# TensorE's program aligned at the guarded expert blocks, and table entries loaded early on TensorE and ScalarE

### What is the reference?

```python
def hierarchical_moe(h, w_rg, b_rg, w_re, b_re, w_gate, w_up, w_down):
    ...
    y = jnp.zeros_like(t)
    for e in range(N_EXPERTS):
        he = jax.nn.silu(t @ w_gate[e]) * (t @ w_up[e])
        y = y + combine[:, e:e + 1] * (he @ w_down[e])
    return y.reshape(B, S, D)

def grouped_moe(h, router_w, router_b, w_gate, w_up, w_down):
    ...
    for e in range(N_EXPERTS_2):
        hidden = jax.nn.silu(t @ w_gate[e]) * (t @ w_up[e])
        out = out + combine[:, e:e + 1] * (hidden @ w_down[e]).astype(jnp.float32)
```

### What was edited?

TensorE and ScalarE load the table entries of a pair (two counts, and the number of blocks before it) into registers at an early point of the pair, and the second expert's number is worked out by an addition.

```diff
+FETCH = 256
...
@@ TensorE, pair
                         ins.then_inc(S("gate_sum"), 1)
+                if first:
+                    pe.wait_ge(S("table"), L + 1)
+                blocks = [pe.value_load(TBL[0:1, L, 0, bass.ds(2 * p + a, 1)], min_val=0, max_val=3) for a in range(2)]
+                before = pe.value_load(TBL[0:1, L, 1, bass.ds(2 * p, 1)], min_val=1, max_val=48)
                 if k == 0:
...
                 down_half(banks[0], 1, wd)
+                pe.addr_align(FETCH, max_nops=0)
                 for a in range(2):
-                    more(p, k, a, wg[a], wu[a], wd[a], final)
+                    more(p, k, a, blocks[a], before if a == 0 else before + blocks[0], wg[a], wu[a], wd[a], final)
...
-            def more(p, k, a, wg, wu, wd, final):
+            def more(p, k, a, nb, b1, wg, wu, wd, final):
-                e = 2 * p + a
-                nb = pe.value_load(TBL[0:1, L, 0, bass.ds(e, 1)], min_val=0, max_val=3)
-                b1 = pe.value_load(TBL[0:1, L, 1, bass.ds(e, 1)], min_val=1, max_val=48)
                 with pe.If(nb > 0):
...
-            pe.wait_ge(S("table"), L + 1)
             pair(0, 0, first=True)
@@ ScalarE, pair
                 p = 2 * q + k
+                blocks = [act.value_load(TBL[0:1, L, 0, bass.ds(2 * p + a, 1)], min_val=0, max_val=3) for a in range(2)]
+                before = act.value_load(TBL[0:1, L, 1, bass.ds(2 * p, 1)], min_val=1, max_val=48)
                 silu(p, k, 0)
...
                 for a in range(2):
-                    more(p, a)
+                    more(blocks[a], before if a == 0 else before + blocks[0])
-            def more(p, a):
-                e = 2 * p + a
-                nb = act.value_load(TBL[0:1, L, 0, bass.ds(e, 1)], min_val=0, max_val=3)
-                b1 = act.value_load(TBL[0:1, L, 1, bass.ds(e, 1)], min_val=1, max_val=48)
+            def more(nb, b1):
                 with act.If(nb > 0):
```

### What did one profiled run look like?

The page is one execution under the profiler, slowest core; times in us unless marked ns, Lnnn a source line. Parts: engine busy times, 40 slices in busy tenths (PEclk is TensorE's granted clock), DMA queues, the critical chain, the costliest instruction groups (busy, mean ns, idle before and its releaser), DMA issues.

```text
span 1474.7 us, 20943 instructions
## 1 busy us (share of the span) xinstructions
PE 1320.9 (90%) x7694; PEld 816.0 (55%) x7695; DVE 571.8 (39%) x1234; ACT 432.6 (29%) x693; POOL 407.8 (28%) x190
## 2 busy tenths in 40 slices
PE   7999998888999899998899898699997979889975
PEld 6886786433433398775233343289886853333422
DVE  5598655412121243545223222367007062322224
ACT  4554433311111146442111111145445331111110
POOL 5893652000000077050000000169964710000000
PEclk9999999999999999999899899999999999999998
DMA  9564569989999984439389999796635479999961
GB/s 356 202 202 174 187 229 342 373 369 409 426 430 427 402 291 156 172 121 427 129 352 417 403 430 427 301 342 234 216 126 214 170 310 408 379 409 423 428 263 78
DMA packets 89629, 448.05 MB, mean 304 GB/s; under 512 B 7804, under 2 KB 9768, under 8 KB 70952
## 3 DMA queue, kind: packets, MB, share of 16 engines
q1 hardware_dynamic: 85856, 445.87, 75.9%
q10 hardware_dynamic: 3656, 0.57, 0.3%
HBM read 445.38 MB, written 1.05 MB: 303 GB/s over the span
## 4 chain that ended last, share of the span: by engine, by line
PE 69%; DMA 12%; DVE 10%; issue 4%; ACT 3%; POOL 2%; ACTq 0%; SPq 0%; DVEq 0%; POOLq 0%
PE ps L430 67%; DMA ring_hi<-in_moe_w_up 7%; DMA ring_lo<-in_w_up 3%; POOL WLO L2564 1%; DMA ring_lo<-in_ada_w 1%; PE ps L895 1%; DVE Z L1980 1%; DVE Z L1968 1%; DVE Z L1981 1%; DVE Z L1979 1%; DMA ring_lo<-in_w_ckv 1%; PE ps L452 1%; POOL RS L2533 1%; ACT WHI L1362 0%; DVE ST L1809 0%
## 5 line engine op out<-in xcount | busy, mean ns | idle before, releaser
L2564 POOL TENSOR_TENSOR WLO<-ring_lo,WHI 128x1024 fp32r<-128x1024 f32 (+1 forms) x154 | 376.9, 2465 | 697.2 <-ACT WHI L1362 695.4
L430 PE MATMUL ps<-ring_lo,Z 128*64 128x512 f32 x1328 | 450.5, 622 | 30.9 <-issue 15.0
L430 PE MATMUL ps<-ring_hi,Z 128*64 128x512 f32 x1072 | 387.4, 613 | 22.8 <-issue 9.5
L430 PEld LDWEIGHTS ps<-ring_lo,Z 128*64 128x64 f32 x1328 | 141.2, 143 | 231.2 <-issue 213.5
L1362 ACT ACTIVATE WHI<-ring_lo 128x1024 fp32r<-128x1024 f32 (+1 forms) x160 | 166.3, 1049 | 208.6 <-PE ps L430 191.3
L430 PEld LDWEIGHTS ps<-ring_hi,Z 128*64 128x64 f32 x1072 | 117.8, 141 | 167.0 <-issue 161.4
L2231 DVE TENSOR_TENSOR Z<-ps,Z 64x512 f32<-64x512 f32 x48 | 33.1, 689 | 352.3 <-ACT Z L1569 349.1
L1569 ACT ACTIVATE Z<-ps 64x512 f32<-64x512 f32 x48 | 28.4, 591 | 365.1 <-PE ps L430 352.3
L430 PE MATMUL ps<-WHI,HTH 128*128 128x512 f32 x320 | 126.4, 395 | 5.0 <-DVE HTL L2433 1.6
L430 PE MATMUL ps<-WHI,HTL 128*128 128x512 f32 x320 | 125.1, 391 | 0.0
L430 PE MATMUL ps<-WLO,HTH 128*128 128x512 f32 x320 | 125.1, 391 | 0.0
(11 more groups left out here) (297 smaller groups left out, 1705.1 us busy)
## 6 DMA issues: line engine op xcount, KB each, us to landing
ring_lo<-in_moe_w_gate SPq DMA_DIRECT2D x25, 2048.0 KB, 15.5
ring_lo<-in_ada_w SPq DMA_DIRECT2D x24, 2048.0 KB, 9.2
ring_hi<-in_moe_w_up SPq DMA_DIRECT2D x23, 2048.0 KB, 16.7
ring_lo<-in_moe_w_down SPq DMA_DIRECT2D x17, 2048.0 KB, 15.9
ring_lo<-in_w_up SPq DMA_DIRECT2D x16, 2048.0 KB, 17.0
ring_hi<-in_moe_w_down SPq DMA_DIRECT2D x15, 2048.0 KB, 13.7
ring_lo<-in_ret_w_in SPq DMA_DIRECT2D x12, 2048.0 KB, 8.9
ring_hi<-in_w_gate SPq DMA_DIRECT2D x10, 2048.0 KB, 15.1
```

What stands on the lines that cost most here:

```text
L430: return nc.tensor.matmul(o, l, r, start=start, stop=stop, skip_group_check=True)
L2564: nc.gpsimd.tensor_tensor(WLO[:, q, 0:size], slot(r)[:, q * size:(q + 1) * size], WHI[:, q, 0:size].bitcast(F32), ALU.subtract).then_inc(S ...
```

### How long did it take before?

| what | before |
|---|---|
| time, median of three | 1477.58 us |
| the profiled execution: its time, its span | 1476.57 us, 1474.7 us |
| TensorE busy | 1320.9 us (90%) |
| VectorE, ScalarE, GpSimd busy | 571.8, 432.6, 407.8 us |
| mean HBM traffic | 303 GB/s |
| instruction queue q8 | 79 packets, 1.29 MB |
| chain that ended last | PE 69%, DMA 12%, DVE 10%, issue 4%, ACT 3% |

### Did it help?

The edit cost 0.59% of the run time.

| what | changed kernel | before, measured with it |
|---|---|---|
| time, median of 11 runs | 1484.15 us (1476.4 to 1490.33) | 1475.49 us (1469.93 to 1480.86) |
| ratio to before, 95% interval | 1.0059 [1.0041, 1.0077] | |
| the profiled execution: its time, its span | 1476.4 us, 1474.6 us | |

The kernel became slower by 0.6%, about 8.7 us. The profiled execution is the fastest of the eleven, so its rows show the new pattern but not the whole loss.

What follows compares the result with a forecast made beforehand. TensorE (84 to 92% busy) and weight transfers (near 427 GB/s) were taken to share the limit in the expert layers. Gains of 4.3 (third layer), 1 (second) and 2 us (ScalarE) sum to 7.3: 1477.6 - 7.3 = 1470.3 us, range 1461 to 1480.

Steps and rivals of the forecast that it cites:

- With both guarded blocks in one fetch block the skips stay inside it.: At TensorE's pair ends: aligned skips over both guarded blocks need no fetch; 4.3 us in the third layer, 1 in the second.
- the long pair starts (3.69, 5.12, 4.35, 3.45 us): Four TensorE pair starts with long issue idle time, read as jumps whose target had to be fetched; usual 0.38 us.
- the 5.12: Second layer's long pair start, read as the loop's back edge; to stay mostly, with 1 us counted as gain.
- The way to the other side: Padding jump ahead of guarded blocks fetches: 3.5 us in each of 24 pairs, two thirds hidden, near 1498 us; slower 0.12.
- Early loads: 2 us from ScalarE, nothing from TensorE: ScalarE's early table loads save about 1 us in each of two guarded blocks that run; TensorE's count nothing.
- TensorE's term: TensorE's loads moved ahead may shorten usual 0.38 us pair starts, but transfers hide most of it; counted as nothing.
- the 1.60 us that were forecast for each guarded block that runs: TensorE's wait for ScalarE's copy, which follows its table loads, when a guarded block runs; about 1 us counted for each.
- transfers cap the gain: Weight transfers take back only what they lost: nothing in the first layer, 4.3 us in the third (390 against 427 GB/s).
- the layer counted at nothing: First layer: its 3.69 us stall precedes a stretch at 427 GB/s, so transfers set its pace; about no gain.

### Why was the prediction wrong?

The main cause of the outcome: the alignment. It puts both guarded blocks of a pair at the start of a fetch block (the piece of program that one packet of the instruction queue brings), but together they don't fit into one. The skip over the second one begins 0.34 to 0.42 us after the jump that entered the block has ended, while the next block is not there yet, and takes 5.3 to 6.0 us in 14 of 24 pairs, where it took over 1 us in 7 of 24 before. With the alignment taken out of the changed kernel it took 0.989 of the time of before (1457.05 us) in place of 1.006; with the alignment alone it took 1.008 (1486.85 us).

- **"With both guarded blocks in one fetch block the skips stay inside it."** This is the step that failed. The diff's premise was taken over and never counted. The count was in the trace: in the changed kernel one guarded block that ran (1403.9 to 1430.2 us) has these matmuls (x77) and weight loads (x75), with eight register and wait instructions:
```profile
1403.90:1430.20 26.30, 19.10 (x77) 6.90 (x75) 6.80 (x18) 3.28 (x7) 0.00 (x0) 0.87 0.58 235
```
  That is about 160 slots (the other one that ran, 705.8 to 733.4 us, has about 185), two blocks are over 300, and the alignment is to 256. With one guarded block per pair on TensorE the same skip took 0.08 to 0.24 us and the kernel 0.991 of before (1459.83 us). The Trainium skill, "Runtime: NRT & Kernel Launch", section "Instruction fetch mechanics", says that instructions come in blocks of 16 KiB, 256 of them, and that a taken branch out of the loaded ones must wait for a fetch. The trace agrees on the size: 89 packets of 1.46 MB together are 16.4 KB each. That the block holds 256 shows here only in this, that one guarded block of about 160 slots fits and two don't.
- **That the long pair starts (3.69, 5.12, 4.35, 3.45 us) are jumps that had to fetch.** Right as to the fetch, wrong as to one place: the 5.12 was put down to the loop's back edge, which the alignment would leave as it is. In the trace of before the second skip there took 4.35 us and the back edge 0.22 (columns: line, engine, operation, count, min/median/max ns, start):
```profile
L1018 PEldq COMPARE_BRANCH  x1: 4348/4348/4348, 830.0 to 830.0; - x1
L1048 PEldq COMPARE_BRANCH  x1: 219/219/219, 834.5 to 834.5; - x1
```
  Two more such stalls, both in the first layer, were not counted at all (in square brackets the idle time before the instruction):
```profile
306.67 0.63 PE L430 MATMUL ps<-ring_hi,Z 128*64 128x512 f32 x1 [4.02 <-issue]
511.13 0.47 PE L430 MATMUL ps<-YHS,SELTS 128*128 128x512 f32 x1 [3.30 <-issue]
```
  In all, seven second skips of the kernel before took 1.7 to 5.0 us and the other 17 at most 0.43. Its code had no alignment, so a skip could come long after its block had been entered, with the next one fetched meanwhile; that is argued, as the trace doesn't show where blocks end. The alignment made 16 long skips out of 7, and the idle time behind long skips, summed over the trace, rose from 24.3 to 49.9 us.
- **The way to the other side: the jump over the padding stalls about 3.5 us in each of 24 pairs, to near 1498 us.** The direction was right and the place mostly not. The padding jump took 1.6 to 3.6 us in 7 of 24 pairs and at most 0.42 us in the others, and in none of the seven did TensorE run idle behind it: the reason for which this path was held unlikely, matmuls queued ahead of the jump, held. But a long jump uses up that queue, and the skip that follows is the long one. With the alignment moved ahead by the turning of the hidden rows and the down products (61 to 129 instructions in the trace, and 6.6 to 10.2 us from the end of the jump to the second skip), all 48 skips took at most 0.44 us and the kernel 0.9915 of before (1460.07 us).
- **Early loads: 2 us from ScalarE, nothing from TensorE.** Mis-sized: TensorE's term was put at nothing, on the ground that transfers hide most of it, and it measured 7.7 us. Without the alignment both together gain 16.4 us (1473.43 to 1457.05); TensorE's alone gain 7.7 (1474.08 to 1466.42). This gain also hid in part what the alignment costs. On TensorE the four loads stood among the last down products, each with its register work and check about 0.6 us of the sequencer. Without them it reaches a skip that must fetch 3 to 4 us ahead of the end of the queued matmuls, where it was 0.2 to 1.5, and most of the fetch is hidden: with both loads early, long skips of 35.7 us in sum left 10.4 us idle, against 24.3 us idle from 28.3 us of skips before. On ScalarE the loads stood on the chain at the end of an expert layer (2.5 us at the end of the first) beside the 1.60 us that were forecast for each guarded block that runs.
- **The 16 us and the alignment don't add.** The alignment alone costs 12.4 to 13.4 us (ratio 1.0084, or 1486.85 - 1473.43), the loads alone gain 16.4, and both together lose 8.7. On top of the alignment the loads are worth little (ratio 1.0084 [1.0064, 1.0105] without, 1.0059 [1.0041, 1.0077] with them). With the alignment, removing TensorE's loads from between the padding jump and the skip only lets the skip wait longer for the same fetch: 2.1 to 3.6 us with them there, 5.3 to 6.0 in most pairs without. Where the next block had to come, the second skip ended 5.5 to 6.8 us after the jump either way, but for two pairs in each kernel with 3.5 to 3.7.
- **That transfers cap the gain, to nothing in the first layer and to 4.3 us in the third.** Right in kind, too tight in size. With the alignment moved ahead and no long skips, the third layer's stretch moved 423 in place of 390 GB/s, and TensorE's waits for up weights rose from 19.6 to 34.1 us. But that kernel's first layer, which starts at 272.6 us in both profiled executions, ended at 503.8 us in place of 514.2, and its third took 253.3 us in place of 260.6, from TensorE's first gather of rows to its last scatter. With both loads early and no alignment the first layer ended at 506.2 us. ScalarE's part is in these numbers. So the layer counted at nothing gave 8 to 10 us. Why the kernel with the alignment moved (0.9915) is no better than the one with none (0.9887) is not shown; longer waits for weights would fit.

What stays open: why the eleven runs of the changed kernel spread over 14 us, with the profiled one at their lower end; those of the kernel before spread over 11 us. The granted clock of the changed kernel's runs lies between 0.958 and 0.967 and is highest in the fastest, which does not tell cause from effect. No profile of a slower run of it was taken.

### What carries over to other kernels?

Count the slots of what a branch jumps over, weight loads and register work included, before aligning it to a fetch block. A block boundary was cheap here when the block had been entered at least 7.6 us before the next one was needed, and dear right behind an alignment, where the next block could be used only 5.5 to 6.8 us after the entry in most pairs; where code doesn't fit, put the alignment well ahead of the branch, or leave it out. Take register loads out of the stretch ahead of a branch: the sequencer's lead over its engine is what hides a fetch.

### What did the runs show of the hardware?

- The trace records branches, and a fetch shows as the branch's own length: 0.2 to 0.4 us with the target there, 5.3 to 6.0 us in most pairs when the skip into the next block begins 0.34 to 0.42 us after the jump into the current one has ended. Of a skip that began at 759.03 us, the block's packet began 3.15 us after, took 1.0 us, and the skip ended 5.57 us after its begin.
- The loop, whose body holds two pairs and so four guarded blocks of about 160 slots each, had long skips in the first round only; in the second every skip took 0.2 us, in every kernel profiled here. In the changed kernel that round runs from 395.2 to 445.9 us in the first layer, and no packet of q8 moved from 399.3 to 469.5 us.
- A table entry loaded into a register of TensorE costs its sequencer about 0.6 us: 0.30 for the load, 0.15 for register work, and the gaps between, in these rows of the kernel before:
```profile
L1016 PEldq TENSOR_LOAD <-TBL x1: 299/299/299, 771.1 to 771.1; - x1
L1016 PEldq FUSED_REGOPS  x1: 146/146/146, 771.4 to 771.4; - x1
L1016 PEldq SEQ_ASSERT  x1: 18/18/18, 771.6 to 771.6; - x1
```
